# Filler matmuls between the units of cached keys: a YOCO-style decoder step with dilated attention on one core

## The chip, the cores and the metric

One NeuronCore of a Trainium2 chip runs the whole kernel. The metric is the device time of one execution in microseconds (us), the median of the runs.

## The reference, cut to what matters

The reference is one inference step of a two-layer decoder, for a prompt of 1024 rows and, with the same weights, a sample group of 8 sequences with 4 new rows each (32 rows). Layer 0 mixes tokens with a convolution, layer 1 with dilated attention in three branches (window and dilation 128/1, 512/4 and 2048/16) of four heads of 64 each. Keys and values are projected once and shared. Each layer ends in a gated feed-forward part with a short convolution.

The change touches the attention of the sample rows against the cached keys:

```python
def _sample_dilated(q, k_all, v_all, bias_g, dil, span):
    ...
    kg = k_all[:, idx]
    vg = v_all[:, idx]
    s = jnp.einsum('nthd,ntmhd->nhtm', q, kg).astype(jnp.float32) * (HEAD_DIM ** -0.5)
    logits = jnp.where(valid[None, None], s + bias_g.T[None, :, None, :], NEG_INF)
    lse = jax.nn.logsumexp(logits, axis=-1)
    p = jnp.exp(logits - lse[..., None])
    o = jnp.einsum('nhtm,ntmhd->nthd', p.astype(v_all.dtype), vg)
    return o, lse.transpose(0, 2, 1)
```

In the branches with dilation each of the 4 rows of a sequence looks at another 128 cached keys, so each row needs key tiles of its own.

## The kernel before, in words

Activations lie transposed in SBUF, 128 features by 1056 columns (1024 prompt rows and 32 sample rows). The dense layers stream weights in units of 128x1024 float32 through four buffers `w_raw`; the engines take turns on them through semaphores, each engine with an order of its own written out by hand. The stages of layer 1 follow each other: shared keys and values, queries (`product(e, "q", ...)`), attention (`pe_attention`), output projection, feed-forward.

`pe_attention` is the program of TensorE in the attention. It has four parts. First, once the zero-padded sample queries `qd` are there (`handoff` 1), a loop over 18 units of cached keys: each waits for its unit (`landed`), runs 8 float32 matmuls with a 128x128 tile of keys as weights and 2 (first 16 units, L1580) or 8 (last two, L1586) query columns as moving operand into `bank[6]`, and lets the buffer go (`att_used`). The trace records each float32 matmul as two, so a unit is 16 records. Second, the scores of the new keys (L1591) into `bank[7]`, and `handoff` 2. Third, `scores(0)` and `scores(1)` of the prompt rows (L1606), with transposes for the softmax of the sample rows (L1675 to L1681). Fourth, a loop of 24 steps for the prompt rows: transposes (`turn`, L1621), scores (L1606), and products with the values (`values`, L1638), with one unit of cached values of the sample rows (`sample_values`, L1662 and L1667) in most steps. L1662 has the same shape as L1580: 16 records with 128x128 weights and 2 columns.

VectorE and ScalarE hold nothing between the copies of the queries and the ends of the scores: VectorE waits for `handoff` 2 to copy `bank[6]` and `bank[7]` (L1305), then adds the bias to the first prompt scores; ScalarE waits for its maxima.

The queue of SyncE issues the loads in this order: units 0 to 3 ahead of the attention; then the keys, the values of the first branch, the sample values, the biases; units 4 to 7, each once `att_used` of unit n-4 has come; then the values of the second and third branch (L744, L747); then units 8 to 21, each again behind the use of unit n-4.

`keep_busy(e, n)` (L371 to L374) issues n matmuls of the 128x128 identity with itself into the first 128 columns of `bank[7]`. Nobody reads the result. The kernel calls it around the norms.

Of the kernel before, what the change touches and what calls it, by code (L numbers as in the profile page):

```python
# [93 lines left out]
def program(nc, ins, outs):  # L94
    with ExitStack() as ctx:
# [126 lines left out]
        def n_land(ph, s, k):  # L222
            return PHASES[ph][1][s] + k
# [147 lines left out]
        def keep_busy(e, n):  # L371

            for _ in range(n):
                e.matmul(bank[7][:, 0:P], eye, eye, start=True, stop=True)  # L374
# [1194 lines left out]
        def pe_attention(e):  # L1569
            e.wait_ge(handoff, 1)  # L1570

            for n in range(18):
                s, k = n % 4, n // 4
                e.wait_ge(landed[s], 16 * (n_land("att", s, k) + 1))
                for pr in range(2):
                    if n < 16:
                        g, q0 = 1 + n // 8, TS_ * (n % 8)
                        for t in range(TS_):
                            cc = ((2 * g + pr) * TSAM + q0 + t) * 2
                            mm = e.matmul(bank[6][:, cc:cc + 2], w_raw[s][:, (pr * TS_ + t) * P:(pr * TS_ + t + 1) * P],  # L1580
                                          qd[:, 2 * g + pr, q0 + t, :], start=True, stop=True)
                    else:
                        for nn in range(4):
                            q0 = TS_ * (4 * (n - 16) + nn)
                            cc = (pr * TSAM + q0) * 2
                            mm = e.matmul(bank[6][:, cc:cc + 8], w_raw[s][:, (nn * 2 + pr) * P:(nn * 2 + pr + 1) * P],  # L1586
                                          qd[:, pr, q0:q0 + TS_, :].rearrange("p t h -> p (t h)"), start=True, stop=True)
                mm.then_inc(att_used[s], 1)
            e.wait_ge(att_in[0], 16)
            for c in range(6):  # L1590
                mm = e.matmul(bank[7][0:TSAM, 64 * c:64 * c + 64], kt[:, c, TP:T], qd[:, c, :, :].rearrange("p t h -> p (t h)"),  # L1591
# [112 lines left out]
        def _(e):  # L1704
# [92 lines left out]
            for c in range(2, 6):  # L1797
                product(e, "q", c % 4, c // 4, c % 2, JB["q"] + c // 2, h_hi, h_lo)
            pe_attention(e)

            for s in (A0, A1):
# [205 lines left out]
```

## Time and profile before

| | |
|---|---|
| time, median of 3 runs | 2800.95 us (2794.38 to 2804.59) |
| profiled execution, its own time | 2803.53 us |
| its span, first to last instruction | 2801.7 us |
| mean granted clock of TensorE, share of full speed | 0.940 |
| TensorE busy with matmuls | 2593.8 us (93%) |
| VectorE busy | 1311.9 us (47%) |
| ScalarE busy | 974.2 us (35%) |
| GpSimd busy | 940.0 us (34%) |

A busy share says how long an engine had an instruction in it. It doesn't say how fast it worked: a matmul at half clock is busy for twice the time. So the granted clock of a stretch has to be read beside it. In the trace PE is the matmuls, PEld the weight loads that overlap them, DVE is VectorE, ACT ScalarE, POOL GpSimd, SPq the DMA queue of SyncE.

### The profile page before, as it was taken

What the parts mean: (1) busy time and instruction counts of PE and PEld (TensorE: products, weight loads), DVE (VectorE), ACT (ScalarE), POOL (GpSimd) and SP (SyncE); (2) the same over time, 40 slices, a digit from 0 to 9 for tenths busy, and PEclk for the clock granted to TensorE, in tenths of its full rate; (3) what the DMA queues carried; (4) which work ended last, traced back from release to release, by engine and by line L of the source; (5) the groups of instructions that cost most, each with busy time, mean ns of one, the idle gap of its engine ahead of it and who ended that gap; (6) DMA issues with size and microseconds to landing.
All of it is one profiled execution on the core that took longest, in us unless ns stands there. A gap on an engine that the chain in (4) does not pass through costs nothing.

```text
span 2801.7 us, 40988 instructions
## 1 busy us (share of the span) xinstructions
PE 2593.8 (93%) x16414; PEld 2459.6 (88%) x16414; DVE 1311.9 (47%) x1515; ACT 974.2 (35%) x2208; POOL 940.0 (34%) x489
## 2 busy tenths in 40 slices
PE   5899989999999999999898988938999999999996
PEld 3777769999999999999898986738999999999996
DVE  3678865554344444444711205685643333333335
ACT  3311214443333343433611303422533333333333
POOL 1322215253344444443341300043444343434330
PEclk7999989999999999999899957768999999999997
DMA  7476540043333444422022162200111111111101
GB/s 266 153 217 198 165 142 31 8 150 142 107 136 140 154 154 154 154 76 76 16 98 65 58 231 76 84 31 16 52 53 46 46 46 42 46 44 46 45 31 68
DMA packets 90315, 270.55 MB, mean 97 GB/s; under 512 B 27584, under 2 KB 37504, under 8 KB 88352
## 3 DMA queue, kind: packets, MB, share of 16 engines
q1 hardware_dynamic: 90144, 267.96, 28.1%
q8 instruction: 145, 2.38, 0.4%
q14 instruction: 26, 0.21, 0.0%
HBM read 236.12 MB, written 58.67 MB: 105 GB/s over the span
## 4 chain that ended last, share of the span: by engine, by line
PE 78%; DVE 8%; issue 5%; DMA 4%; ACT 2%; SPq 2%; POOL 1%; POOLq 0%; DVEq 0%; ACTq 0%
PE bank L263 48%; PE bank L1512 17%; PE bank L282 3%; DMA w_raw<-in_ws 1%; PE bank L1580 1%; PE bank L1725 1%; PE bank L1662 1%; DMA w_raw<-in_att 1%; PE bank L305 1%; PE bank L381 1%; POOL w_lo L249 1%; PE bank L368 1%; SPq L653 1%; PE bank L1540 1%; PE bank L1606 1%
## 5 line engine op out<-in xcount | busy, mean ns | idle before, releaser
L263 PE MATMUL bank<-h_hi,w_hi 128*128 128x352 f32 x2832 | 617.6, 326 | 16.0 <-issue 9.7
L263 PE MATMUL bank<-h_hi,w_lo 128*128 128x352 f32 x2832 | 612.2, 324 | 0.0
L263 PE MATMUL bank<-h_lo,w_hi 128*128 128x352 f32 x2832 | 611.4, 324 | 0.0
L249 POOL TENSOR_TENSOR w_lo<-w_raw,w_hi 128x1024 fp32r<-128x1024 f32 x182 | 483.9, 2660 | 133.5 <-ACT w_hi L1056 120.1
L263 PEld LDWEIGHTS bank<-h_hi,w_hi 128*128 128x128 f32 x2832 | 481.4, 189 | 38.8 <-issue 27.6
L1159 DVE SCALAR_TENSOR_TENSOR cv<-u,cwb,cv 128x1072 f32<-128x1072 f32 x88 | 154.1, 1751 | 758.7 <-ACT cv L916 758.7
L263 PEld LDWEIGHTS bank<-h_hi,w_lo 128*128 128x128 f32 x2832 | 488.0, 188 | 0.0
L263 PEld LDWEIGHTS bank<-h_lo,w_hi 128*128 128x128 f32 x2832 | 482.1, 188 | 0.0
L245 POOL CAST w_hi<-w_raw 128x1024 fp32r<-128x1024 f32 x168 | 204.6, 1218 | 604.1 <-DMA w_raw<-in_ws 327.6
L476 ACT ACTIVATE tb<-bank,mod 128x352 f32<-128x352 f32 x552 | 261.0, 544 | 254.8 <-PE bank L1512 173.0
L787 POOL TENSOR_TENSOR z_lo<-cv,z_hi 128x1024 fp32r<-128x1024 f32 x44 | 110.4, 2508 | 472.8 <-ACT z_hi L934 472.8
L486 DVE TENSOR_TENSOR x<-x,tb 128x1056 f32<-128x1056 f32 x192 | 253.4, 1320 | 6.6
L1512 PE MATMUL bank<-z_hi,w_hi 128*128 128x352 f32 x1056 | 229.5, 326 | 15.4 <-POOL z_lo L788 15.3
L903 ACT COPY u<-hist 128x16 f32 (+1 forms) x88 | 18.4, 209 | 637.6 <-PE bank L263 630.1
L1512 PE MATMUL bank<-z_hi,w_lo 128*128 128x352 f32 x1056 | 229.9, 326 | 0.0
L1512 PE MATMUL bank<-z_lo,w_hi 128*128 128x352 f32 x1056 | 229.3, 325 | 0.0
L1512 PEld LDWEIGHTS bank<-z_hi,w_hi 128*128 128x128 f32 x1056 | 180.7, 189 | 24.6 <-POOL z_lo L788 15.9
L485 DVE TENSOR_TENSOR tb<-tb,mod 128x32 f32<-128x32 f32 x192 | 99.4, 518 | 211.8 <-ACT tb L479 211.8
L1512 PEld LDWEIGHTS bank<-z_lo,w_hi 128*128 128x128 f32 x1056 | 182.7, 189 | 0.0
L1512 PEld LDWEIGHTS bank<-z_hi,w_lo 128*128 128x128 f32 x1056 | 181.0, 191 | 0.0
L1161 DVE SCALAR_TENSOR_TENSOR cv<-u,cwb,cv 128x1072 f32<-128x1072 f32 x88 | 135.2, 1537 | 11.9 <-DVE cv L1159 0.6
L916 ACT ACTIVATE cv<-u,cwb 128x1072 f32<-128x1072 f32 x88 | 113.0, 1284 | 14.3 <-ACT u L907 14.0
(239 smaller groups left out, 2862.9 us busy)
## 6 DMA issues: line engine op xcount, KB each, us to landing
w_raw<-in_ws SPq DMA_DIRECT2D x182, 512.0 KB, 5.4
w_mod<-in_wm SPq DMA_DIRECT2D x72, 512.0 KB, 5.9
out_kvs<-in_cache SPq DMA_DIRECT2D x8, 4088.0 KB, 19.8
w_modf<-in_wm SPq DMA_DIRECT2D x40, 512.0 KB, 4.2
w_raw<-in_att SPq DMA_DIRECT2D x36, 512.0 KB, 3.5
shifts<-full SPq DMA_DIRECT2D x128, 129.5 KB, 2.4
x<-in_xt SPq DMA_DIRECT2D x8, 1056.0 KB, 10.7
out_kvs<-in_cache SPq DMA_DIRECT2D x8, 1016.0 KB, 9.2
```

The source lines that it names most:

```text
L245: e.tensor_copy(w_hi[s][:, :], w_raw[s][:, :]).then_inc(hi_done[s], 1)
L249: e.tensor_tensor(w_lo[s][:, :], w_raw[s][:, :], w_hi[s][:, :].bitcast(F), ALU.subtract).then_inc(split[s], 1)
L263: mm = e.matmul(bank[3 * b + c][:, 0:CW], w[s][:, kk * P:(kk + 1) * P], a[:, kk, c * CW:(c + 1) * CW], start=(kk == 0 and q == 0), stop=(k ...
L282: mm = e.matmul(bank[3 * s + c][:, 0:CW], w[s][:, kk * P:(kk + 1) * P], a[:, kk, c * CW:(c + 1) * CW], start=(kk == 0 and q == 0), stop=(k ...
L476: nc.scalar.activation(tbuf[:, c * CW:c * CW + w], bank[3 * b + c][:, 0:w], ACT.Identity, scale=gate0, **kw)
L485: ch(e.tensor_tensor(ts, ts, gates.unsqueeze(2).to_broadcast([P, NS, TS_]), ALU.mult))
L486: e.tensor_tensor(xm, xm, tbuf[:, :], ALU.add).then_inc(x_final, 1)
L787: e.tensor_tensor(z_lo[zi][:, 0:TP], cv[1][:, 0:TP], z_hi[zi][:, 0:TP].bitcast(F), ALU.subtract)
L916: nc.scalar.activation(cv[w][:, :], u[w][:, 0:UC], ACT.Identity, scale=cwb[:, cs, 0:1].rearrange("p o n -> p (o n)"), bias=cwb[:, cs, 3:4] ...
L1159: ch(e.scalar_tensor_tensor(cv[w][:, :], u[w][:, 1:1 + UC], cwb[:, cs, 1:2].rearrange("p o n -> p (o n)"), cv[w][:, :], ALU.mult, ALU.add))
L1161: e.scalar_tensor_tensor(cv[w][:, :], u[w][:, 2:2 + UC], cwb[:, cs, 2:3].rearrange("p o n -> p (o n)"), cv[w][:, :], ALU.mult, ALU.add).th ...
L1512: mm = e.matmul(bank[3 * b + c][:, 0:CW], w[s][:, m * P:(m + 1) * P], z[zi][:, c * CW:(c + 1) * CW], start=(zi == 0 and q == 0), stop=(zi ...
```

## The change

Behind the matmuls of each of the 18 units of cached keys TensorE issues six matmuls of the identity with itself into `bank[7]`. They come after the instruction that releases the unit's buffer. Nothing else is changed.

```diff
@@ -1586,6 +1586,7 @@
                             mm = e.matmul(bank[6][:, cc:cc + 8], w_raw[s][:, (nn * 2 + pr) * P:(nn * 2 + pr + 1) * P],
                                           qd[:, pr, q0:q0 + TS_, :].rearrange("p t h -> p (t h)"), start=True, stop=True)
                 mm.then_inc(att_used[s], 1)
+                keep_busy(e, 6)
             e.wait_ge(att_in[0], 16)
             for c in range(6):
                 mm = e.matmul(bank[7][0:TSAM, 64 * c:64 * c + 64], kt[:, c, TP:T], qd[:, c, :, :].rearrange("p t h -> p (t h)"),
```

## Rows read from the trace of the kernel before

**Rows 1.** The page: shares of the chain that ended last, by engine.
```profile
PE 78%; DVE 8%; issue 5%; DMA 4%; ACT 2%; SPq 2%; POOL 1%; POOLq 0%; DVEq 0%; ACTq 0%
```

**Rows 2.** Windows: stretch, busy us by engine with counts, then granted clock, DMA share, GB/s.
```profile
1600.00:1615.00 15.00, 15.00 (x95) 15.00 (x94) 0.00 (x0) 1.24 (x4) 0.00 (x0) 1.00 0.00 1
1618.30:1651.00 32.70, 27.36 (x128) 27.19 (x128) 0.00 (x0) 0.09 (x1) 0.00 (x0) 0.51 1.05 353
1651.00:1685.20 34.20, 34.19 (x160) 34.19 (x160) 0.00 (x0) 0.00 (x0) 0.00 (x0) 0.50 0.42 143
...
1741.20:1749.00 7.80, 7.80 (x76) 6.86 (x74) 4.91 (x28) 3.56 (x16) 0.00 (x0) 0.94 0.28 81
1749.00:1771.70 22.70, 22.70 (x117) 18.74 (x116) 10.30 (x53) 6.81 (x30) 0.00 (x0) 0.50 0.25 90
```

**Rows 3.** Timeline of PE, cached keys and what follows: start us, length us, what.
```profile
1618.32 13.54 PE L1580 MATMUL bank<-qd,w_raw 128*128 128x2 f32 x64 [2.51 <-DVE qd L1195]
1634.21 13.81 PE L1580 MATMUL bank<-qd,w_raw 128*128 128x2 f32 x64 [2.35 <-DMA w_raw<-in_att]
1651.01 27.47 PE L1580 MATMUL bank<-qd,w_raw 128*128 128x2 f32 x128 [2.99 <-DMA w_raw<-in_att]
1678.34 6.97 PE L1586 MATMUL bank<-qd,w_raw 128*128 128x8 f32 x32
1685.24 1.49 PE L1591 MATMUL bank<-qd,kt 128*32 128x64 f32 x12
1686.66 3.36 PE L1606 MATMUL bank<-kt,qt 64*128 64x128 f32 x16
```

**Rows 4.** Waits from 1614 to 1705 us: who waited for whom, us, times, longest.
```profile
ACT logits L982 <- DVE stat L1213: 71.5, 1, 71.5
DVE s_sb L1305 <- PE bank L1591: 68.5, 1, 68.5
...
PE bank L1580 <- DMA w_raw<-in_att: 5.3, 2, 3.0
```

**Rows 5.** Timeline of SyncE's queue over the same units.
```profile
1624.88 7.35 SPq L719 DMA_DIRECT2D w_raw<-in_att  x4
1632.27 0.73 SPq L744 DMA_DIRECT2D v<-out_v  x1
1633.04 3.37 SPq L747 DMA_DIRECT2D v<-out_v  x2
1637.82 47.86 SPq L719 DMA_DIRECT2D w_raw<-in_att  x14
```

**Rows 6.** Timeline of PE in the loop over the prompt rows.
```profile
1737.10 1.55 PE L1638 MATMUL bank<-pt,v 128*64 128x128 f32 x12
...
1741.20 2.08 PE L1662 MATMUL bank<-pc,w_raw 128*128 128x2 f32 x16
1743.22 0.88 PE L1638 MATMUL bank<-pt,v 128*64 128x128 f32 x12
...
1745.47 1.95 PE L1662 MATMUL bank<-pc,w_raw 128*128 128x2 f32 x16
1747.35 0.88 PE L1638 MATMUL bank<-pt,v 128*64 128x128 f32 x12
...
1749.06 1.23 PE L1606 MATMUL bank<-kt,qt 64*128 64x128 f32 x8
1750.21 3.57 PE L1662 MATMUL bank<-pc,w_raw 128*128 128x2 f32 x16
1753.72 1.12 PE L1638 MATMUL bank<-pt,v 128*64 128x128 f32 x8
...
1756.97 3.57 PE L1662 MATMUL bank<-pc,w_raw 128*128 128x2 f32 x16
```

**Rows 7.** Timeline of PE around two norms: the kernel's own fillers, L374.
```profile
521.54 4.18 PE L374 MATMUL bank<-ident 128*128 128x128 f32 x36
...
529.84 2.06 PE L374 MATMUL bank<-ident 128*128 128x128 f32 x8
531.69 2.83 PE L381 MATMUL bank<-ident,cols 128*128 128x128 f32 x18
...
1974.27 4.05 PE L381 MATMUL bank<-ident,cols 128*128 128x128 f32 x18 [0.57 <-DVE cols L402]
```

## The prediction

> **What bounds the kernel now.** I read the page first, for the chain of work that ended last: TensorE has 78% of it [rows 1]. That says that TensorE's own time is mostly the kernel's time, but not that each stretch runs as fast as it could. So I went on to the stretch that the diff touches.
>
> The timeline of TensorE gives it whole [rows 3]: 18 units from 1618.32 to 1685.24 us, that is 66.9 us, in three groups of 4, 4 and 10 units. Two waits for a unit's DMA lie between the groups, 2.35 and 2.99 us, 5.3 us in sum [rows 3, 4]. The rest, 61.6 us, is 288 records of matmuls in a row, 3.43 us a unit (27.47 / 8). Nothing lies beside it: VectorE waits 68.5 us and ScalarE 71.5 us for what comes after it [rows 4]. What is added here goes to the end, less what falls into those two waits.
>
> The windows show why a unit takes 3.43 us [rows 2]. The granted clock is 1.00 in the dense matmuls before 1615 us, and 0.51 and 0.50 through the cached keys: the lower of the two levels, 1.2 GHz. The same form in the later loop, L1662, takes 3.57 us (start to next start 3.51) at that clock, and 1.95 (1.88) where the clock is 2.4 GHz [rows 6]. So a unit has two prices: 3.43 and 1.88 us. The load of 128x128 weights sets both, since only 2 columns move. Note that 27.47 us of these matmuls back to back, with no idle time, did not raise the clock [rows 2, 3].
>
> **The change part by part.** It removes and moves nothing. It adds 18 x 6 = 108 fillers. The kernel's own fillers give the price. At 2.4 GHz 18 of them (36 records) take 4.18 us [rows 7], 0.232 each, so six take 1.39 us. At 1.2 GHz four of them (8 records) take from 529.84 to 531.69 us, 0.46 each [rows 7], so six take 2.78 us. The 18 records of L381 at the low clock, of the same shape, bound it from below: 4.05 us, 0.225 a record with its tail, 2.70 for twelve; I take 2.78. A unit with fillers then costs 3.43 + 2.78 = 6.21 us at 1.2 GHz and 1.88 + 1.39 = 3.27 us at 2.4 GHz. Before it is 3.43.
>
> So all hangs on the clock. At 2.4 GHz the fillers pay for themselves almost exactly. At 1.2 GHz they cost 18 x 2.78 = 50.0 us. Of that the two waits take back 5.3: four units' fillers (11.1 us) lie ahead of each. Could the second wait survive? Unit 8 landed at 1651.0; the queue issues it behind the values of two branches, and these behind the use of unit 3 [rows 5]. The fillers of units 0 to 2, 8.3 us, stand ahead of that use; the landing moves by at most as much, to 1659.3. Units 4 to 7 at the low clock end near 1667. It is there in time. So the upper end is 50.0 - 5.3 = 44.7 us.
>
> No fetch is made late: the fillers stand behind the release of the buffer, and four buffers cover a landing. Bank 7 is free at that time, and L1591 overwrites it on the same engine: no new wait, 0 us.
>
> Which clock? The first unit starts at 1.2 GHz after 2.51 us idle [rows 2, 3], before any filler. The fillers must then raise the clock, and hold it. The nearest rows are the later loop, which alternates the same narrow matmuls with wide ones [rows 6]. At 1.2 GHz: 3.51 us narrow, then wide ones from 1753.72 to 1756.97, 3.25 us, and so on; the clock stayed at 0.50 from 1749.0 to 1771.7 [rows 2]. It rose at about 1741.2, after wide ones from 1737.10 on, 4.1 us: 12 records of L1638 took 1.55 us before and 0.88 after. At 2.4 GHz: 1.88 us narrow, and wide ones from 1743.22 to 1745.47, 2.25 us, held it; 1.88 narrow and 1.71 wide (1747.35 to 1749.06) were followed by its fall [rows 6]. The change makes 3.43 narrow and 2.78 wide at the low clock, 1.88 narrow and 1.39 wide at the high one. Both wide parts are shorter than those that did nothing or were followed by a fall. Against that, fillers are denser: each record fills the array alone, where two records of L1638 (64 columns of weights) start together. So I expect something between: the clock rises now and then, where a pack of fillers lies well, and falls soon after. I take 4 of 18 units at the high clock, each saving 6.21 - 3.27 = 2.94 us, 11.8 in sum. From the rows I can only say that it is more than 0 and less than half: in the later loop the high clock came and went with bursts wider than these.
>
> The sum: 50.0 - 5.3 - 11.8 = 32.9 us. Against the profiled execution's own time (2803.53, span 2801.7) that is 2836.4. The median of the runs shown, 2800.95, lies 2.6 below it, so I forecast 2834. With 2 to 7 units at the high clock it would be 24 to 39 us, 2825 to 2840.
>
> The Trainium skill (TensorE: Matmul & The Clock Gate, Part 1, and its section on why this matters) says that the clock is given by how busy the array was of late, and that idle gaps between bursts lose it. Read plainly, fillers that leave no gap between units would keep it at 2.4 GHz, which is the first rival below. This trace does not agree with the plain reading: 27.47 us of matmuls without a gap stayed at 1.2 GHz [rows 2, 3]. That the engine always has an instruction is not enough; which instructions it has matters, and whether six fillers a unit are enough is the open question.
>
> **Rivals.**
>
> *The clock is raised early and held.* For it: the fillers are dense, and the pattern has no idle time of its own. Suppose that three units run at 1.2 GHz (18.6 us) and 15 at 2.4 (49.1 us): 67.7 us, against 66.9 before. A wait for unit 8 of 0 to 3 us may stay. Behind the stage the clock is high for L1591 and L1606 (4.8 us by starts and tail, half of it on the way to VectorE's first copy and bias), which gives 1 to 2 us back. Net -1 to +3 us: 2800 to 2804, with a late rise up to 2810. This is the case on the other side, not slower. It decides if a wide part of 1.39 us between narrow ones of 1.88 us holds 2.4 GHz; the row that was followed by a fall had 1.71 us, but thinner.
>
> *The clock never rises.* For it: 22.7 us of narrow and wide matmuls in turn, with wide parts of about 3.25 us, that did not raise it [rows 2, 6]. The full 44.7 us: 2801 + 44.7 = 2846.
>
> *The clock is high from the first units.* 18 x 3.27 = 58.9 us, and waits for unit 4 (landed 1634.2, units 0 to 3 end at 1631.4: 2.8 us) and for unit 8 (1651.0 against 1647.3: 3.7 us): the last unit ends at 1683.7, 1.5 us earlier, with 2 us from L1591 and L1606: 2797. Against it: the 2.51 us idle before the first unit, and these waits, are each as long as the one in which the clock went down [rows 3].
>
> **How the numbers follow.** Up and down, the clock mostly low: 0.42. Never raised: 0.17. Held: 0.38. High from the start: 0.03. The range reaches from the held case, 2798, to the never raised one with some spread, 2848. The forecast's own range is 2825 to 2840. A measurement of this kernel tells from about 0.5%, 14 us: the first two cases are slower by more, the held one is the same, nothing in the stage can give 14 us back (the whole high-clock case gives 4). So faster 0.02, same 0.39, slower 0.59.
>
> **What the profile after would show.** Right: 216 records of L374 more, in packs of 12; the stage from 1618 to L1591 about 100 us long instead of 67; granted clock 0.53 to 0.62 in it; no wait for a unit's DMA; the same times behind it. Wrong: a clock near 1.0 from the third unit on, units of 3.3 us (the held case, and then likely a short wait before unit 8); or 0.50 throughout and 6.2 us each. Also wrong: a filler that takes less than 0.23 us, or weight loads of the next unit that run under the fillers, so that a unit's price isn't the sum of its parts.

## The result, and the profile after

The changed kernel takes 2832.86 us, the median of 4 runs (2825.73 to 2837.13). The kernel before takes 2802.77 us beside it (4 runs, 2794.38 to 2804.8). The ratio is 1.0098, with a 95% interval from 1.0082 to 1.0114: 30 us slower. The forecast was 2834, with a range of 2798 to 2848. The total fits, but by luck: the profile shows that most of the way to it does not.

The page of the changed kernel, its counts and the chain (before: [rows 1]):

```profile
span 2831.5 us, 41420 instructions
PE 2621.4 (93%) x16630; PEld 2485.2 (88%) x16630; DVE 1319.2 (47%) x1515; ACT 975.2 (34%) x2208; POOL 940.1 (33%) x489
PE 80%; DVE 7%; issue 5%; DMA 3%; POOL 2%; ACT 2%; SPq 1%; POOLq 0%; DVEq 0%; ACTq 0%
```

There are 216 matmul records more than before, two for each of the 108 fillers. The timeline of TensorE shows the units (before: [rows 3]):

```profile
1613.19 2.82 PE L1580 MATMUL bank<-qd,w_raw 128*128 128x2 f32 x16 [2.51 <-DVE qd L1195]
1615.87 2.91 PE L374 MATMUL bank<-ident 128*128 128x128 f32 x12
1618.57 3.41 PE L1580 MATMUL bank<-qd,w_raw 128*128 128x2 f32 x16
...
1624.54 3.41 PE L1580 MATMUL bank<-qd,w_raw 128*128 128x2 f32 x16
1627.81 2.91 PE L374 MATMUL bank<-ident 128*128 128x128 f32 x12
1630.51 2.14 PE L1580 MATMUL bank<-qd,w_raw 128*128 128x2 f32 x16
1632.51 1.58 PE L374 MATMUL bank<-ident 128*128 128x128 f32 x12
1633.93 1.85 PE L1580 MATMUL bank<-qd,w_raw 128*128 128x2 f32 x16
1635.63 1.58 PE L374 MATMUL bank<-ident 128*128 128x128 f32 x12
1637.06 1.84 PE L1580 MATMUL bank<-qd,w_raw 128*128 128x2 f32 x16
...
1650.84 2.91 PE L1580 MATMUL bank<-qd,w_raw 128*128 128x2 f32 x16 [4.24 <-DMA w_raw<-in_att]
...
1690.44 0.86 PE L1592 MATMUL bank<-qd,kt 128*32 128x64 f32 x12
1691.22 1.79 PE L1607 MATMUL bank<-kt,qt 64*128 64x128 f32 x16
```

And the windows of the same stretch, with the granted clock (before, 0.50 and 0.51: [rows 2]):

```profile
1618.50:1630.50 12.00, 12.00 (x58) 12.00 (x57) 0.00 (x0) 0.00 (x0) 0.00 (x0) 0.50 1.05 378
1633.90:1646.40 12.50, 12.50 (x114) 12.50 (x113) 0.00 (x0) 0.00 (x0) 0.00 (x0) 1.00 1.00 223
1650.80:1668.00 17.20, 17.16 (x83) 17.16 (x84) 0.00 (x0) 0.00 (x0) 0.00 (x0) 0.52 0.30 108
1671.00:1690.00 19.00, 19.00 (x172) 19.00 (x171) 0.00 (x0) 0.00 (x0) 0.00 (x0) 1.00 0.48 166
```

Three units run at 1.2 GHz, five at 2.4; then TensorE waits 4.24 us for a unit's DMA, the clock is lost, three more units run at 1.2, and the last seven at 2.4. Six fillers do raise the clock here, and it then stays up until that wait. A unit takes 5.97 us at 1.2 GHz (1618.57 to 1624.54) and 3.13 at 2.4 (1633.93 to 1637.06). The stage lasts from 1613.19 to 1690.44 us: 77.3 us, 10.3 more than before. Then the fast clock gives back 1.4 us, up to the first transposes of the prompt loop.

So this stage and what lies just behind it make up 9 of the 30 us. The table splits the profiled executions at the same instructions of TensorE: the first unit, the scores of the new keys, the first transposes of the prompt rows (L1621), the first matmul of the output projection (L1812), the first of the second feed-forward part (L282), the last matmul. In brackets stand the us at the low clock.

| us | before | after | difference |
|---|---|---|---|
| ahead of the first unit | 1618.3 (109) | 1613.2 (99) | -5.1 |
| cached keys | 66.9 (67) | 77.3 (34) | +10.3 |
| to the prompt loop | 15.4 (12) | 14.0 (9) | -1.4 |
| prompt loop | 175.7 (92) | 186.8 (121) | +11.1 |
| output projection and norm | 107.2 (24) | 107.4 (20) | +0.2 |
| second feed-forward part to the last matmul | 803.2 (20) | 817.8 (38) | +14.6 |
| behind it | 15.0 | 15.0 | 0 |

The first line lies ahead of the change, and it differs between repeats of one kernel too (1618.3 us before, 1615.1 in e1, 1617.4 in e2). The largest item begins 300 us behind the change, in a part that the diff doesn't touch. The waits of TensorE show it, for 720 us of the second feed-forward loop (2020 to 2740 us). Before:

```profile
PE bank L263 <- issue: 4.3, 4, 1.3
```

After:

```profile
PE bank L263 <- issue: 12.4, 8, 2.6
PE bank L263 <- ACT u L907: 1.1, 1, 1.1
```

(The second line is a wait at the start of the loop; its like in the kernel before, 1.7 us, lies ahead of these 720 us.)

"Issue" is a stall for which the profile knows no releaser. Each lies where the loop turns back. Around one of the four turns, timeline and windows of the changed kernel:

```profile
2188.77 0.58 PE L263 MATMUL bank<-h_hi,w_hi 128*128 128x352 f32 x2 [0.69 <-issue]
2191.97 0.45 PE L263 MATMUL bank<-h_hi,w_hi 128*128 128x352 f32 x1 [2.61 <-issue]
2192.22 1.08 PE L263 MATMUL bank<-h_lo,w_hi 128*128 128x352 f32 x3
```

```profile
2180.00:2188.00 8.00, 8.00 (x50) 7.79 (x49) 3.21 (x2) 0.00 (x0) 5.53 (x3) 1.00 0.20 68
2192.00:2196.00 4.00, 4.00 (x14) 4.00 (x14) 3.46 (x3) 0.37 (x2) 0.00 (x0) 0.50 0.43 134
```

There are two stalls in a row where there was one of about 1.1 us, and behind them the clock is down: three records of L263 take 1.08 us instead of 0.65. At each of the four turns the clock is then low for 3.4 or 6.8 us; in the kernel before it stays up there. The queue that carries instructions moved three packets around the turn shown, 2185 to 2196 us, as many as around a turn of the kernel before (2168 to 2180 us):

```profile
q8 instruction: 3, 0.05, 1.6%
```

### The profile page after: what moved, and what is told of

The parts are those of the page before. It is cut to its first block, busy times and chain, and to the rows that moved or that the text cites. A ratio compares the mean times of both kernels' runs of the same rounds, so it can differ in the third digit from the quotient of the medians.

```text
span 2831.5 us, 41420 instructions
## 1 busy us (share of the span) xinstructions
PE 2621.4 (93%) x16630; PEld 2485.2 (88%) x16630; DVE 1319.2 (47%) x1515; ACT 975.2 (34%) x2208; POOL 940.1 (33%) x489
## 4 chain that ended last, share of the span: by engine, by line
PE 80%; DVE 7%; issue 5%; DMA 3%; POOL 2%; ACT 2%; SPq 1%; POOLq 0%; DVEq 0%; ACTq 0%
PE bank L263 48%; PE bank L1512 16%; PE bank L282 4%; PE bank L1663 1%; PE bank L374 1%; PE bank L1580 1%; DMA w_raw<-in_ws 1%; PE bank L1726 1%; POOL w_lo L249 1%; PE bank L1622 1%; PE bank L381 1%; PE bank L1639 1%; PE bank L368 1%; PE bank L305 1%; PE bank L1607 1%
## 5 line engine op out<-in xcount | busy, mean ns | idle before, releaser
L263 PE MATMUL bank<-h_hi,w_hi 128*128 128x352 f32 x2832 | 621.5, 327 | 23.5 <-issue 17.6
L263 PE MATMUL bank<-h_lo,w_hi 128*128 128x352 f32 x2832 | 614.8, 325 | 0.0
L263 PE MATMUL bank<-h_hi,w_lo 128*128 128x352 f32 x2832 | 614.1, 324 | 0.0
L263 PEld LDWEIGHTS bank<-h_hi,w_hi 128*128 128x128 f32 x2832 | 483.6, 190 | 37.2 <-issue 27.5
L263 PEld LDWEIGHTS bank<-h_lo,w_hi 128*128 128x128 f32 x2832 | 485.8, 190 | 9.8 <-issue 9.8
L263 PEld LDWEIGHTS bank<-h_hi,w_lo 128*128 128x128 f32 x2832 | 489.9, 189 | 0.0
L1512 PE MATMUL bank<-z_hi,w_hi 128*128 128x352 f32 x1056 | 229.5, 326 | 15.4 <-POOL z_lo L788 15.3
L1512 PEld LDWEIGHTS bank<-z_lo,w_hi 128*128 128x128 f32 x1056 | 182.7, 189 | 0.0
L916 ACT ACTIVATE cv<-u,cwb 128x1072 f32<-128x1072 f32 x88 | 113.1, 1286 | 14.3 <-ACT u L907 14.0
## 6 DMA issues: line engine op xcount, KB each, us to landing
x<-in_xt SPq DMA_DIRECT2D x8, 1056.0 KB, 11.1
```

Source lines behind the costliest of these rows:

```text
L263: mm = e.matmul(bank[3 * b + c][:, 0:CW], w[s][:, kk * P:(kk + 1) * P], a[:, kk, c * CW:(c + 1) * CW], start=(kk == 0 and q == 0), stop=(k ...
L916: nc.scalar.activation(cv[w][:, :], u[w][:, 0:UC], ACT.Identity, scale=cwb[:, cs, 0:1].rearrange("p o n -> p (o n)"), bias=cwb[:, cs, 3:4] ...
L1512: mm = e.matmul(bank[3 * b + c][:, 0:CW], w[s][:, m * P:(m + 1) * P], z[zi][:, c * CW:(c + 1) * CW], start=(zi == 0 and q == 0), stop=(zi ...
```

## The experiments

Each kernel is compared with runs of before on the same chip. The questions: is the loss in the loop one of the fillers, or of where the loop lies in the instruction stream? What do the fillers cost by themselves? And what decides the clock?

**e1 and e2: empty instructions.** Both are the kernel before with this in the 16.8 us in which TensorE waits inside the output projection, n = 432 or 176:

```diff
             for pair in range(2):
+                if pair == 1:
+                    for _ in range(n):
+                        e.nop(nofuse=True)
                 e.wait_ge(at_["o_ready"], 5 if pair == 0 else 8)
```

> The kernel before, without fillers, and 432 empty instructions on TensorE (as many instructions as the 108 fillers are: two weight loads and two matmuls each) in the 16.8 us in which TensorE waits inside the output projection. Theory A, where the instructions of the second feed-forward loop lie: its stalls at the turn of the loop grow as in the changed kernel (idle on issue in the loop 12.4 us against 4.3), and with the clock lost behind them the loop takes 15 to 17 us longer: about +15 us in all, if the empty instructions fit into the wait. Theory B, the fillers themselves (more power or a clock upset that lasts): the loop is as before, 740 us, total 0 to +5 us.

> The kernel before with 176 empty instructions at the same place. If instructions are fetched in blocks of 256 (the page shows 2.38 MB in 145 packets of instruction DMA, 16.4 KB each), 176 moves the loop against the blocks as 432 does (432 = 256 + 176). Theory A with blocks: the same +15 us as with 432. Theory A without blocks (the distance itself counts): another number, likely less. Theory B: 0.

Measured: ratios 1.0009 (0.9993 to 1.0025) and 0.9998 (0.9983 to 1.0012), last stage 802.7 and 803.3 us. They decide nothing. The page of both counts 40988 instructions, exactly as before, and the same 145 packets of instruction DMA: the empty instructions left nothing in the trace, and added nothing to what was fetched. What they are good for is as two repeats of the kernel before: prompt loop 182.7 and 183.2 us, where the first profile had 175.7.

**e3: the changed kernel with 80 of them.**

```diff
 # the changed kernel, and in the same place
+                    for _ in range(80):
+                        e.nop(nofuse=True)
```

> The changed kernel with 80 empty instructions more at the same place, 512 in all, two whole blocks of 256. Theory A with blocks: the stalls in the second feed-forward loop go back to about 4 us and the loop to 740 us, the total to about +15 us over before (10 in the cached keys, the rest in the loop over the prompt rows). Theory B: the loop stays at 755 us, total +30 us.

Measured: 1.0086 (1.0059 to 1.0112), and again 41420 instructions: a repeat of the changed kernel. Its last stage takes 820.3 us, so the loss in the loop comes back. But its cached keys take 63.0 us, not 77.3: only two units at 1.2 GHz, and a wait for the DMA of 1.33 us, after which the clock stayed up:

```profile
PE bank L1580 <- DMA w_raw<-in_att: 1.3, 1, 1.3
1646.00:1677.00 31.00, 30.57 (x273) 30.57 (x274) 0.00 (x0) 0.00 (x0) 0.00 (x0) 1.00 0.57 189
```

So the 10 us of the first profile are not a fixed price of the fillers; they hang on how late unit 8 comes. How often that is, these two profiles don't show. Of the five executions of e3 the profiled one (2821.03 us, mean granted clock 0.945) and one more (2820.6, 0.946) lie apart from the other three (2832.59 to 2839.89, 0.941 to 0.943), and the first profile of the changed kernel (2833.26, 0.941) is like those three. The long wait may well be the more frequent case on that chip.

**e4: three fillers a unit.**

```diff
-                keep_busy(e, 6)
+                keep_busy(e, 3)
```

(with 40 empty instructions, which again left nothing in the trace).

> Three fillers a unit instead of six, and 40 empty instructions, 256 in all, so that the loop behind lies against the blocks as before. Theory C, the clock is raised only by a pack of six or so: with three it stays at 1.2 GHz through the units, each 3.43 + 1.39 = 4.8 us, 86.8 us less nothing for waits: stage about 87 us against 69.4, +17 us, more than with six. Rival, cost goes with the number of fillers: half of what six cost in this stage (+10), so +5 us.

Measured: 1.0037 (1.0021 to 1.0053). The window over the 18 units:

```profile
1621.30:1705.70 84.40, 84.40 (x396) 84.25 (x396) 0.00 (x0) 0.02 (x1) 0.00 (x0) 0.50 0.63 196
```

Half as many fillers cost more in this stage, 84.5 us against 66.9, because the clock never rises: 18 x (3.27 + 1.42) = 84.4, the narrow matmuls of a unit and three fillers at 1.2 GHz. The rival (cost by number) falls. The total rose by only 11 us, though, since the last stage took 796.1 us, 7 less than before. The page has fewer packets of instructions:

```profile
q8 instruction: 110, 1.80, 0.3%
```

Before it is 145 packets, after it is 147. The 216 added instructions seem to have moved the loop to a place where it isn't fetched anew at each turn. That is theory A from the other side, by accident, and the next two runs ask it on purpose.

**e5 and e6: real instructions, no fillers in the keys.** The kernel before, with small matmuls in the same wait (32x32 weights, 2 columns; four instructions each), n = 108 or 54:

```diff
+                if pair == 1:
+                    for _ in range(n):
+                        e.matmul(bank[7][0:32, 0:2], ident[0:32, 0:32], ident[0:32, 0:2], start=True, stop=True)
                 e.wait_ge(at_["o_ready"], 5 if pair == 0 else 8)
```

> The kernel before without fillers in the cached keys, and 108 matmuls of 32x32 by 2 columns, each four instructions, in the 16.8 us in which TensorE waits inside the output projection. They add 432 real instructions ahead of the second feed-forward loop, as the fillers do (the empty ones of the first two runs left no instruction in the trace, so these ask again). Theory A, code position: loop stage about 818 us against 803, 147 fetches of instructions, total +15 us. Theory B, the fillers themselves: 803 us, total 0.

> The same with 54 small matmuls, 216 instructions, the number by which the three fillers a unit moved the loop. Theory A: no fetches within the loop, about 110 in all, loop stage about 796 us, total -7 us. Theory B: the three fillers' loop was quick by chance; 803 us, 145 fetches, total 0.

Measured: 108 of them give 1.0052 (1.0036 to 1.0069), 2820.25 us against 2805.17; 54 give 0.9979 (0.996 to 0.9998), 2799.12. The 54 lie wholly under the wait, in the timeline of e6:

```profile
1893.29 3.58 PE L1809 MATMUL bank<-ident 32*32 32x2 f32 x108
1910.17 1.25 PE L1815 MATMUL bank<-o_hi,w_hi 128*128 128x352 f32 x3 [13.30 <-DVE o_lo L1291]
```

The last stage takes 816.8 and 796.7 us. Waits in the loop (2020 to 2740 us) with 108:

```profile
PE bank L263 <- issue: 13.6, 8, 2.6
```

With 54 that answer is empty, and in the same 720 us there are 8 packets of instruction DMA, where the kernel before has 44. With 54:

```profile
q8 instruction: 8, 0.13, 0.1%
```

Before:

```profile
q8 instruction: 44, 0.72, 0.4%
```

The eight all come in the first 140 us. From 2159 to 2738 us the trace of e6 has no packet of instructions, while the loop turns four times and TensorE is never idle; the window of the same 579 us, with 54 and before:

```profile
2159.00:2738.00 579.00, 579.00 (x3586) 579.00 (x3585) 219.40 (x212) 220.96 (x541) 233.64 (x134) 1.00 0.12 42
2159.00:2738.00 579.00, 574.69 (x3553) 573.54 (x3553) 218.01 (x210) 218.58 (x535) 229.35 (x131) 1.00 0.13 43
```

Theory A is shown. 432 instructions ahead of the loop cost 15 us, with no filler in the keys; 216 gain about 6. Both were matmuls with their weight loads. The fillers' loss in the loop (817.8 and 820.3 us against 816.8 here) comes from where they push it, within 1 to 4 us.

**e7: the changed kernel, moved on.** Six fillers a unit, and 10 small matmuls in the same wait.

```diff
 # the changed kernel, and
+                    for _ in range(10):
+                        e.matmul(bank[7][0:32, 0:2], ident[0:32, 0:32], ident[0:32, 0:2], start=True, stop=True)
```

> The changed kernel and 10 small matmuls in the same wait: 432 + 40 = 472 = 216 + 256 instructions. If only the place within a block of 256 counts, the loop lies as with 216: 796 us, no fetches in it. Then the total is what the cached keys and the loop over the prompt rows cost alone, less 7: about +5 us (between -5 and +12). If the distance itself counts, the loop stays near 818 us and the total near +27 us.

Measured: 0.999 (0.9975 to 1.0005), 2804.03 us against 2805.17. Forty instructions more take back nearly all of the loss. The last stage takes 793.5 us, 111 packets of instruction DMA. A shift of 472 acts as one of 216, so it is the place that counts and not the distance, and steps of 256 fit. No other step was tried. Cached keys: 64.6 us.

**e8: the idle time ahead of the first unit filled too.**

```diff
         def pe_attention(e):
+            keep_busy(e, 10)
             e.wait_ge(handoff, 1)
```

> The changed kernel and 10 fillers more in the 2.5 us of idle time ahead of the first unit (2.2 us at 2.4 GHz), 472 instructions in all. Theory D, the three slow units at the start are the price of that idle time: with it filled the clock never falls there, units 0 to 3 take 12.5 us, a wait for unit 4 follows; stage of the cached keys about 62 to 68 us against 77 in the changed kernel. Rival: the first units run at 1.2 GHz anyway, 77 us. Loop stage 796 us as in the run before this one, total about 0 (-8 to +5).

Measured: 0.9963 (0.9947 to 0.9979), 2797.65 us against 2805.17: the fastest of all. The timeline:

```profile
1612.34 2.39 PE L374 MATMUL bank<-ident 128*128 128x128 f32 x20
1615.01 1.95 PE L1581 MATMUL bank<-qd,w_raw 128*128 128x2 f32 x16 [0.28 <-DVE qd L1195]
1616.82 1.58 PE L374 MATMUL bank<-ident 128*128 128x128 f32 x12
...
1632.76 3.57 PE L1581 MATMUL bank<-qd,w_raw 128*128 128x2 f32 x16 [4.98 <-DMA w_raw<-in_att]
1636.20 2.91 PE L374 MATMUL bank<-ident 128*128 128x128 f32 x12
1638.90 2.17 PE L1581 MATMUL bank<-qd,w_raw 128*128 128x2 f32 x16
```

Theory D holds for the clock: with the 2.51 us of idle time filled it isn't lost, and the first four units run at 2.4 GHz. But in this stage the time isn't won. They end earlier and then wait 4.98 us for unit 4, which the DMA brings no sooner; the stage is 65.0 us, as in e7 (64.6). The total is still 6 us under e7's (the intervals just overlap), and no stage behind the first unit shows them: the two profiles differ by 7 us ahead of it (1615.0 against 1622.0), a stretch that differs between repeats as well. Where the 6 us come from stays open.

**e9 and e10: the queue's order.** Units 4 to 11 ahead of the values and biases of the prompt rows, in e9 on top of e8, in e10 on top of e6:

```diff
             v = outs["v"]
+            for n in range(4, 12):
+                att_unit(n)
             e.dma_start(v_sb[0][:, :, :], ...
...
-            for n in range(4, 8):
-                att_unit(n)
...
-            for n in range(8, 22):
+            for n in range(12, 22):
                 att_unit(n)
```

> The kernel of e8 (six fillers a unit, ten ahead), and in SyncE's queue units 4 to 11 are issued right behind the keys, ahead of the values and biases of the prompt rows. Theory E: the last waits for a unit's DMA go (4.98 us in e8, and the clock lost behind it), all 18 units run at 2.4 GHz in 3.12 us: stage of the cached keys 56 to 58 us against 65, total about 8 us under e8, some -15 us against before. Rival: the values now come late for the prompt rows, and TensorE waits there instead: total as in e8.

> The same order in the queue without any filler in the keys, with the 54 small matmuls of e6 so that the second feed-forward loop lies well. The units stay at 1.2 GHz: 61.6 us for the stage, against 66 in e6; total 4 us under e6, some -10 us against before. If it equals e9, fillers in the keys are worth nothing; by the unit prices (3.43 against 3.12 us, and 1.5 us behind) e9 should be 5 to 7 us faster.

Measured: e9 0.999 (0.9978 to 1.0002), e10 0.9977 (0.9966 to 0.9989). Theory E falls. In e9 twelve units in a row run at 2.4 GHz, and then one line of the waits says the rest:

```profile
PE bank L1581 <- DMA w_raw<-in_att: 7.7, 1, 7.7
```

The values and biases (3 and 1.2 MB) have to be moved at some time in this stage. Behind them unit 12 comes 7.72 us late in e9, and 6.36 late in e10. The stages are 67.6 and 67.3 us. The rival, too, is not quite it: TensorE waited no longer in the prompt rows (6.0 us for the DMA there in e9, 7.8 in e8); it waited in the units. And e9 was expected 5 to 7 us under e10. It came out 3 us above (2803.79 against 2800.46 us, with intervals that overlap), and the stages are equal: where the DMA sets this stage's time, fillers that hold the clock buy nothing.

**e11: four fillers a unit,** ten ahead, and 36 small matmuls for the position.

```diff
-                keep_busy(e, 6)
+                keep_busy(e, 4)
```

> Four fillers a unit instead of six, ten ahead of the first unit, and 36 small matmuls to keep the position (472 instructions). Theory F: four fillers do not hold 2.4 GHz; the clock falls within the first units and stays down, a unit costs 3.43 + 1.8 = 5.1 to 5.2 us, the stage about 88 to 92 us, total about +16 us. Rival: four hold it once it is up; units of 2.7 us, the stage limited by the DMA, 60 to 65 us, total as in e8 or a little less.

Measured: 1.0048 (1.003 to 1.0066). The timeline:

```profile
1616.18 1.95 PE L1581 MATMUL bank<-qd,w_raw 128*128 128x2 f32 x16 [0.28 <-DVE qd L1195]
1617.99 1.14 PE L374 MATMUL bank<-ident 128*128 128x128 f32 x8
1618.96 1.84 PE L1581 MATMUL bank<-qd,w_raw 128*128 128x2 f32 x16
1620.67 2.05 PE L374 MATMUL bank<-ident 128*128 128x128 f32 x8
1622.51 3.41 PE L1581 MATMUL bank<-qd,w_raw 128*128 128x2 f32 x16
```

The clock starts at 2.4 GHz, is gone with the second unit's fillers, and stays down; the stage takes 89.3 us. Theory F holds. With four fillers this is the dearest of the stages, with six one of the cheapest; five were not tried.

All profiled executions together, in us, with the time at the low clock in brackets:

| kernel | cached keys | prompt loop | last stage | instruction packets |
|---|---|---|---|---|
| before | 66.9 (67) | 175.7 (92) | 803.2 | 145 |
| e1, e2 (as before) | 66.8, 67.0 | 182.7 (109), 183.2 (106) | 802.7, 803.3 | 145 |
| e5, no fillers, +432 | 65.4 (65) | 187.8 (121) | 816.8 | 147 |
| e6, no fillers, +216 | 65.7 (65) | 186.7 (121) | 796.7 | 110 |
| e10, no fillers, +216 | 67.3 (66) | 186.0 (116) | 796.0 | 110 |
| after, e3, six fillers, +432 | 77.3 (34), 63.0 (10) | 186.8 (121), 185.3 (115) | 817.8, 820.3 | 147 |
| e7, six fillers, +472 | 64.6 (17) | 183.5 (106) | 793.5 | 111 |
| e8, e9, six and ten ahead, +472 | 65.0 (7), 67.6 (10) | 183.2 (106), 187.0 (117) | 796.2, 793.6 | 111 |
| e4, three fillers, +216 | 84.5 (84) | 178.6 (98) | 796.1 | 110 |
| e11, four and ten ahead, +472 | 89.3 (85) | 185.0 (115) | 796.4 | 111 |

## Why the prediction was right in its number and wrong in its reasons

**Unit prices: right.** A unit at 1.2 GHz was put at 6.21 us and took 5.97; six fillers in it, put at 2.78, took 2.70. At 2.4 GHz 3.27 was forecast and 3.13 measured, the fillers 1.42 against 1.39. With three and four fillers, too, the prices of the parts add up to the stage (84.4 against 84.5 measured).

**The clock: the step that failed.** "I take 4 of 18 units at the high clock" and "So I expect something between": it was 12 of 18 in the changed kernel, 16 in e3, 15 in e7. In the runs with six fillers a low clock rose after one to three units. It then stayed up to the next long wait (4.24 us in the changed kernel, 4.98 in e8, 7.72 in e9) or to the end of the stage; one wait of 1.33 us did not lose it. That is the first rival, given 0.38. It put the stage with what lies behind at -1 to +3 us; e3 and e7 come out a little better still, at -5.3 and -3.7 us: 63.0 and 64.6 us against the 66.9 of before (65.4 to 67.0 in all five profiles without fillers and with the queue as before), and 1.4 less behind. The argument from the later loop rests on a misread row. The wide part "of 1.71 us, followed by a fall" did not end at 1749.06: L1606 starts there and is wide too, up to 1750.21 [rows 6], so the part is 2.86 us long, and the fall lies inside it, some 1.0 us after its start:

```profile
1747.40:1748.30 0.90, 0.90 (x14) 0.73 (x14) 0.16 (x2) 0.73 (x4) 0.00 (x0) 1.00 0.00 0
1748.40:1750.20 1.80, 1.80 (x12) 1.26 (x10) 1.76 (x6) 1.14 (x6) 0.00 (x0) 0.50 0.85 275
```

So that row doesn't show that a wide part of 1.71 us is too short. Besides, the argument took the length of a wide part alone. The prediction named the objection, that fillers are denser, and gave it too little: 1.42 us of fillers held. No run varies how dense a wide part of one length is, so that this is the reason is not shown. By the Trainium skill (TensorE: Matmul & The Clock Gate, Part 1, and its section on why this matters), read plainly, fillers that leave no gap hold the clock, as the prediction said; with six a unit it was so. With four the clock was lost although there is no gap between the first units (e11), so the prediction's objection to the plain reading stands as well.

**The waits: one is left.** "It is there in time" relied on the low clock. In the changed kernel unit 8 came 4.24 us late, and the clock lost there cost three units at 1.2 GHz, 3 x (5.97 - 3.13) = 8.5 us. With the wait itself, 2.9 us longer, and one slow unit more at the start, 2.8, that makes up the 14.3 us between this profile (77.3) and e3 (63.0). Why unit 8 landed later in one than in the other is open.

**The signs.** Of what was to be seen if the prediction was right, the 216 records in packs of 12 came. The stage of 100 us (77.3), a clock of 0.53 to 0.62 in it (0.78, from 34 us at half clock), no wait for a DMA (4.24 us) and the same times behind it (+11.1 and +14.6 us) did not. What came is the sign that it gave for being wrong: units of 3.1 to 3.3 us at a clock near 1.0 and a wait before unit 8.

**What stood in for it: the position of the loop.** The forecast sum of 32.9 us for the cached keys came to +10.3 in the first profile, -3.9 in e3 and -2.3 in e7, each with 1.4 less behind. Half of the total is a term that the prediction put at nothing ("the same times behind it"): 432 instructions more on TensorE, which move the second feed-forward loop. One iteration is some 1755 instructions in the trace: 864 matmuls, 863 weight loads and 28 for control. In a good position it turns with no packet of instructions and no stall. Before, each iteration brought 9 packets, and the four stalls are 4.3 us in sum; after, there are as many packets (43 in the 720 us against 44), but eight stalls of 12.4 us. e5 has this without the fillers: +15 us. The clock is part of it: behind the longer stalls it falls, 38 us at the low clock in the last stage against 20. By an estimate from these numbers, 8.1 us more of stalls and half of 18 us make 17, against 14.6 measured.

The Trainium skill (Runtime: NRT & Kernel Launch, Instruction fetch mechanics) says that TensorE's instruction memory is 128 KiB, refilled in blocks of 16 KiB or 256 instructions, and that a taken branch has to wait for a fetch when its target isn't in the current window of two pages. The packets of 16.4 KB (2.38 MB / 145) and the stalls at the turns agree. The window of two pages does not: e6 turns 1755 instructions four times without fetching one again. By an estimate from that section's sizes 8 blocks fit, and a loop of 6.9 blocks (1755 / 256) touches 7 or 8, according to where it starts. That may be what makes the difference between no fetch and a fetch at each turn, but no run here shows the block borders: it is argued, not shown. Why the same number of packets costs four short stalls in one position and eight in another is open as well.

**The prompt loop: mostly the choice of the profile.** It took 175.7 us in the profile of before, the shortest of the thirteen, and 178.6 to 187.8 in the others, with fillers or without. Its shortest and longest values are those with the least and the most time at the low clock, 92 and 121 us. Without fillers it is 175.7 to 187.8, with them 178.6 to 187.0. So the +11.1 of the first comparison cannot be put down to the change.

**The sum again.** From medians: +15 us for the position (e5). The changed kernel on top of e5 is 1.0086 - 1.0052 = 0.34% in e3, and 1.0098 - 1.0052 = 0.46% in the first result: 9 to 13 us. These ratios go across groups of runs, e3 on another chip than e5, and both have few runs. In the good position fillers cost 0.999 - 0.9979 = 0.11%, 3 us (e7 against e6, whose intervals overlap). What is left between 3 and 13 us is not settled. A late unit with the clock lost behind it is one part, which the changed kernel's profile shows and those of e3 and e7 do not; the times of e3 above suggest that it is often there. How often, one profile of each kernel can't tell.

**Chances.** "Nothing in the stage can give 14 us back" holds. That a stage elsewhere can add 15 was not among the rivals, and should have been.

## What to carry to other kernels

Instructions added ahead of a long loop are a change to that loop: compare the instruction packets on the page and, since their number can stay the same (145 and 147 here), the stalls on "issue" at the loop's turns before a difference is put down to the instructions themselves, and try a few cheap ones elsewhere as a control (54 small matmuls in an idle stretch, 3.6 us there, were worth 6 us in all). Fillers are worth their price only if they hold the clock and nothing behind them waits for a DMA: six a unit break even here at best, three or four cost 18 to 22 us in this stage, and the ten in time that was idle anyway (e8) cost nothing that shows. A total that agrees with a forecast confirms nothing about its terms until each stage has been compared.

## What the runs showed of the hardware that was not expected

- The position alone of a loop of some 1755 TensorE instructions is worth some 20 us of 2800: 794 to 797 us in the good one, 803 in that of before, 817 to 820 in the third. The good one was seen in seven kernels, that of before in three profiles of one program, the third in three profiles of two programs.
- Empty instructions (nop) on TensorE left no trace: 40988 instructions with 432 of them and without.
- 108 records of 32x32 weights and 2 columns ran in 3.58 us at 2.4 GHz, 0.033 us each (e6), where 16 of 128x128 weights and 2 columns take 1.85 us at 2.4 GHz, 0.11 each, and 3.41 at 1.2. So narrow records follow the granted clock too. And they did not keep it: 216 of the small ones in a row took 9.37 us in e5, with a granted clock of 1.00 in the first 3.4 us and 0.50 behind, though TensorE was never idle in them.
- An idle time of 2.51 us was followed by the fall of the clock in each of the kernels that had it ahead of the units; 1.33 us within them was not (e3). In e8, with the idle time filled, the clock was 2.4 GHz through the first four units.
